# A decoder layer on eight cores: order of the first loads, norm products split over three engines, weight-ring places by release, and recurrences begun with the output projection

## What was changed

The first weight slot is issued at once (it waited for the sixth eighth of the first tile of x); slot 1 waits for the whole first tile, and the second tile of x waits for slot 1. The first FFN group of half 1 takes 4 slots tile by tile, not 3. Of most inner norms three of eight products (two in some) are made in another way: ScalarE multiplies x by the norm's weight before the sums are known, GpSimd multiplies by the root after; the first norm of half 1 keeps its products on VectorE but for one of its last tile. The final norm's shared products are done in this manner too, and on other tiles. A weight slot takes the place whose last reader comes first, not place s modulo 6. The recurrences of chunks 8 to 16 are woven into output projection and second FFN of half 0 together, with one slot more before a chunk's last step. One ready-made sum of the next half stands later in the projection of half 0.

```diff
@@ the planner @@
-OB_GATES, OB_XBC, OB_END, OB_LAST = (0, 1, 2, 3, 6, 7), (0, 1, 2, 3, 4, 5), (0, 1, 2, 3), tuple(range(8))
+OB_GATES, OB_XBC, OB_END, OB_LAST = (0, 1, 2, 3, 6, 7), (0, 1, 2, 3, 4, 5), (0, 1, 2, 3), (0, 1, 2, 3, 5, 7)
+def pooled(j, h, ti):
+    if (j, h) == (0, 0) or (j, h, ti) in ((2, 0, 1), (2, 1, 2)):
+        return (2, 5, 7), (0, 1, 2, 3)
+    if (j, h, ti) in ((1, 0, 1), (1, 1, 2)):
+        return (2, 5), (4, 5)
+    if (j, h) == (0, 1):
+        return ((5,), (3,)) if ti == 2 else ((), ())
+    return (2, 5, 7), (4, 5, 6, 7)
+def pooled_end(h, ti):
+    if h == 1 and ti in (1, 3):
+        return (1, 3, 5, 7), (4, 5, 6, 7)
+    if ti == 4:
+        return (1, 4), (4, 6)
+    return (), ()
-HEAD = [4, 3]
+HEAD = [4, 4]
-            part += [("DT", h), q[0], ("GA", h, ti), ("DU", h)] + nxt[:1] + [q[1]] + nxt[1:2]
+            part += [("DT", h), q[0], ("GA", h, ti), ("DU", h)] + nxt[:1] + [q[1]]
...
-            out.append(("DE", h))
+            out += nxt[1:2] + [("DE", h)]
...
-            [("mty", p), ("o4b", p)] + ld("v"), [("mtg", p)] + ld("g"), [("mix", p)]]
+            [("mty", p), ("o4b", p)] + ld("v"), [("mtg", p)] + ld("g")] + ([[]] if p in CHUNKS[1] else []) + [[("mix", p)]]
-    o += wo_units(0, lambda ti: norm(2, 0, ti))
-    u = ffn_units(1, 0, lambda ti: norm(2, 0, nA - 1) if ti == 0 else [], none)
+    u = wo_units(0, lambda ti: norm(2, 0, ti)) + ffn_units(1, 0, lambda ti: norm(2, 0, nA - 1) if ti == 0 else [], none)
     o += merge(u, rec_slots(1, 8))
+def places(slot_rel):
+    place, prev, turns = [], [], []
+    holds = [None] * NR
+    for s in range(len(slot_rel)):
+        b = min(range(NR), key=lambda k: (holds[k] is not None, 0 if holds[k] is None else slot_rel[holds[k]], k))
+        place.append(b)
+        prev.append(holds[b])
+        turns.append(1 + (turns[holds[b]] if holds[b] is not None else 0))
+        holds[b] = s
+    return place, prev, turns
@@ ScalarE @@
                 def squares(i, h, ti, dst, gcol):
...
                         act(dst(kc), xT[:, kc, gsl], AF.Square).then_inc(sem["ac"], 1)
+                        if kc in i["pooled"]:
+                            b, until, _ = i["pooled"][kc]
+                            if until:
+                                at.wait_ge(*until)
+                            at.wait_ge("pvg", 16)
+                            act(buf[b][:, 0:n], xT[:, kc, gsl], AF.Copy, scale=pv[:, gcol + kc:gcol + kc + 1]).then_inc(sem["ac"], 1)
...
-                def Y2(i, h, ti, kc):
-                    n = xtile(h, ti)[1]
-                    if i["pool"]:
-                        o = buf[i["ob"][0][0]][:, 0:n]
-                        at.wait_ge("pl", i["pl"] + 1)
-                        act(o, o, AF.Copy, scale=pv[:, PV_GF + kc:PV_GF + kc + 1]).then_inc(sem["ac"], 1)
@@ GpSimd @@
                     if s >= NR:
-                        at.wait_ge("pe", P.slot_rel[s - NR])
-                    elif s == 0:
-                        at.wait_ge("xk5", 16)
+                        at.wait_ge("pe", P.slot_rel[P.prev[s]])
+                    elif s == 1:
+                        at.wait_ge("xk7", 16)
                     elif s == 4:
                         at.wait_ge("x1", 16)
...
+                def N2(i, j, h, ti, kc):
+                    t0, n, gsl, xsl = xtile(h, ti)
+                    if i["pool"]:
+                        at.wait_ge("ac", max(i["pool"][2], i["rs"]))
+                        at.wait_ge("pe", max(i["sq"], i["xfree"]))
+                        tt(X[:, kc, xsl], buf[i["pool"][0]][:, 0:n], rstd[:, 0:n], ALU.mult).then_inc(sem["gx"], 1)
                 def Y2(i, h, ti, kc):
-                    t0, n, gsl, xsl = xtile(h, ti)
+                    n = xtile(h, ti)[1]
                     if i["pool"]:
-                        b, until = i["ob"][0]
-                        if until:
-                            at.wait_ge(*until)
-                        at.wait_ge("ac", i["rs"])
-                        at.wait_ge("dv", i["x"])
-                        tt(buf[b][:, 0:n], xT[:, kc, gsl], rstd[:, 0:n], ALU.mult).then_inc(sem["pl"], 1)
+                        o = buf[i["pool"][0]][:, 0:n]
+                        at.wait_ge("ac", max(i["pool"][2], i["rs"]))
+                        tt(o, o, rstd[:, 0:n], ALU.mult).then_inc(sem["gx"], 1)
@@ SyncE, loads of x @@
+                    if (h, ti) == (0, 1):
+                        at.wait_ge("w1", 16)
                     if (h, ti) != (0, 0):
                         c = xtile(h, ti)[2]
                         e.dma_start(out=xT[:, :, c], in_=xv[:, :, c]).then_inc(sem[n], 16)
```

More of the change, by code:

```diff
@@ L399, in make_order, with spread @@
     return o
-def spread(order, slots, first_use, last_use):
+def places(slot_rel):
[8 more added lines that the diff above has]
+    return place, prev, turns
+def spread(order, prev, first_use, last_use):
     freed = {}
-    for s in range(len(slots) - NR):
-        freed.setdefault(last_use[s], []).append(s + NR)
+    for s in range(NR, len(prev)):
+        freed.setdefault(last_use[prev[s]], []).append(s)
     out = [("WL", s) for s in range(NR)]
@@ L430, in __init__ @@
         self.dt_ready, self.dec_ready = {}, {}
-        c = dict(pe=0, ac=0, dv=0, pl=0)
-        turn = dict(ob=0, th=0, sc=0, pa=0)
+        c = dict(pe=0, ac=0, dv=0, pl=0, gx=0)
+        turn = dict(ob=0, th=0, sc=0, pa=0, gb=0)
         self.row_rel, self.room = {}, {}
@@ L441, in __init__ @@
         gread = 0
-        rread = ("dv", 0)
+        rread = {}
         y1pe = 0
@@ L483, in __init__ @@
                 i["xfree"] = max(xread[b] for b in cols_of(h, ti))
-                c["ac"] += 8
+                i["sq"], i["pooled"] = [], {}
+                kcs, bufs = pooled(*u[1:]) if k == "NS" else pooled_end(*u[1:])
+                for kc in range(8):
+                    c["ac"] += 1
+                    i["sq"].append(c["ac"])
+                    if kc in kcs:
+                        take(i, "gb" if k == "NS" else "ob", bufs, ("gx", c["gx"] + 1 + kcs.index(kc)))
+                        c["ac"] += 1
+                        i["pooled"][kc] = i["gb" if k == "NS" else "ob"][-1] + (c["ac"],)
             elif k in ("N1", "Y1"):
-                i["rstd"] = rread
-                i["sq"] = self.at[("NS" if k == "N1" else "YS",) + u[1:]]["ac"]
+                i["rstd"], rread = rread, {}
+                i["sq"] = self.at[("NS" if k == "N1" else "YS",) + u[1:]]["sq"]
                 self.bank_rel.append(("ac", c["ac"] + 1))
@@ L497, in __init__ @@
                 i["xfree"] = max(xread[b] for b in cols_of(h, ti))
-                c["dv"] += 1
-                rread = ("dv", c["dv"])
-                self.xn.setdefault((j, h, ti), []).append(c["dv"])
+                i["pool"] = self.at[("NS", j, h, ti)]["pooled"].get(kc)
+                by = "gx" if i["pool"] else "dv"
+                c[by] += 1
+                rread[by] = c[by]
+                self.xn.setdefault((j, h, ti), []).append((by, c[by]))
             elif k == "Y2":
@@ L504, in __init__ @@
                 i["x"] = self.xready[(h, ti, kc)]
-                take(i, "ob", OB_END if ti < NTILE[h] else OB_LAST, None)
-                i["pool"] = (h, ti) == (1, 1) or (ti == 4 and kc in (1, 4, 7))
+                i["pool"] = self.at[("YS", h, ti)]["pooled"].get(kc)
+                by = "gx" if i["pool"] else "dv"
                 if i["pool"]:
-                    c["pl"] += 1
-                    c["ac"] += 1
-                else:
-                    c["dv"] += 1
-                rread = ("pl", c["pl"]) if i["pool"] else ("dv", c["dv"])
+                    i["ob"] = [i["pool"][:2]]
+                else:
+                    take(i, "ob", OB_END if ti < NTILE[h] + 1 else OB_LAST, None)
+                c[by] += 1
+                rread[by] = c[by]
             elif k == "FA":
@@ L648, in __init__ @@
                 first_use.setdefault(s, u)
-        self.order = spread(self.order, self.slots, first_use, last_use)
+        self.place, self.prev, self.turns = places(self.slot_rel)
+        self.order = spread(self.order, self.prev, first_use, last_use)
         self.total = c
@@ L794, in build @@
         R2b, R3b = Rk[2][:].bitcast(BF16), Rk[3][:].bitcast(BF16)
-        names = ("consts pvg pvec wgk conv init onesb aexp pe ac dv pl stq stx stv stz stg "
+        names = ("consts pvg pvec wgk conv init onesb aexp pe ac dv pl gx stq stx stv stz stg "
                  "ldxc ldqkb ldz ldg lda ldv R gtm decT xsm xsb scT xdt xdtw t2 dST yi yx stm t1 ST STb tz "
@@ L819, in slotv @@
         def slotv(s):
-            return ring[:, (s % NR) * 2048:(s % NR + 1) * 2048]
+            return ring[:, P.place[s] * 2048:(P.place[s] + 1) * 2048]
         xsem = {(0, 0): "x0", (0, 1): "x1", (1, 0): "x2", (1, 1): "x3", (1, 2): "x4"}
@@ L846, in weights @@
                 def weights(s):
-                    at.wait_ge("w%d" % (s % NR), 16 * (s // NR + 1))
```

(55 more changed lines are left out.)

## What the kernel has to compute

```python
def _rms(x, w):
    out = xf * lax.rsqrt(jnp.mean(xf * xf, axis=-1, keepdims=True) + EPS) * w
# one layer (DEPTH = 1); D_MODEL 1024, D_FF 2816
x = x + 0.5 * _swiglu(_rms(x, g_ffn1), w_ffn1_in, w_ffn1_out)
z, xbc, dt, q, k, v, g, gk_lr = _split(_rms(x, g_mix) @ w_in, ...)
# SSD group: causal convolution of xbc, state recurrence over chunks, gated norm with silu(z)
# GLA group: gated linear attention over chunks, norm, silu(g)
mixed = concatenate([y, o]); x = x + mixed @ w_out
x = x + 0.5 * _swiglu(_rms(x, g_ffn2), w_ffn2_in, w_ffn2_out)
y = _rms(x, g_final)        # plus the new states of both groups
```

## The kernel as it stood

| | us |
|---|---|
| median of 3 runs (1476.36 to 1705.76) | 1476.69 |
| the profiled execution's own time | 1475.69 |
| its span, slowest core (all: 1463.1 to 1474.0) | 1474.0 |
| PE busy | 1368.5 (93%) |
| DVE busy | 869.2 (59%) |
| ACT busy | 528.8 (36%) |
| POOL busy | 344.8 (23%) |

### Its profile

The page is one execution under the profiler, slowest core; times in us unless marked ns, Lnnn a source line. Parts: engine busy times, 40 slices in busy tenths (PEclk is TensorE's granted clock), DMA queues, the critical chain, the costliest instruction groups (busy, mean ns, idle before and its releaser), DMA issues.

```text
span 1474.0 us, 25277 instructions; the slowest of 8 cores (1463.1 to 1474.0 us)
## 1 busy us (share of the span) xinstructions
PE 1368.5 (93%) x7789; PEld 723.4 (49%) x7789; DVE 869.2 (59%) x1640; ACT 528.8 (36%) x1236; POOL 344.8 (23%) x485
## 2 busy tenths in 40 slices
PE   3899999989779999999899998999999999999994
PEld 1344444334346666665445433454444555665663
DVE  1444454547458767776855647766677655454654
ACT  3201002468333233334567633342433432203024
POOL 1000010001224344443210313444444100100002
PEclk9899999999889999999999999999999999999998
DMA  8853543456857856564456753756563442644513
GB/s 182 222 84 64 81 72 62 86 131 153 183 131 204 217 110 128 124 120 94 90 145 151 182 115 82 148 132 128 130 133 76 73 74 47 105 82 77 121 40 129
DMA packets 107937, 173.60 MB, mean 118 GB/s; under 512 B 26376, under 2 KB 63264, under 8 KB 107808
## 3 DMA queue, kind: packets, MB, share of 16 engines
q0 software_dynamic: 26784, 86.16, 35.8%
q1 hardware_dynamic: 81024, 85.84, 18.8%
HBM read 219.95 MB, written 38.16 MB: 175 GB/s over the span
## 4 chain that ended last, share of the span: by engine, by line
PE 77%; DVE 8%; ACT 4%; issue 4%; DMA 4%; POOL 2%; SPq 0%; DVEq 0%; POOLq 0%; ACTq 0%
PE pd L839 73%; PE pr L839 3%; DVE b_xn L1350 2%; DMA b_x<-xT 2%; DVE b_buf L1350 2%; ACT b_buf L1092 1%; DMA zg_t<-b_buf 1%; ACT L1092 1%; POOL b_buf L1605 1%; ACT b_dec L1092 1%; DVE b_x L1350 1%; POOL b_bca L1605 1%; DMA b_ring<-wst 1%; DVE b_xdt L1347 1%; DVE b_mtok L1350 0%
## 5 line engine op out<-in xcount | busy, mean ns | idle before, releaser
L839 PE MATMUL pd<-b_xn,b_ring 128*128 128x384 bf16 (+2 forms) x4040 | 786.8, 353 | 37.0 <-DVE b_xn L1350 18.5
L839 PEld LDWEIGHTS pd<-b_xn,b_ring 128*128 128x128 bf16 (+1 forms) x4040 | 396.1, 99 | 398.9 <-issue 74.2
L839 PE MATMUL pd<-b_gT,b_ring 128*128 128x384 bf16 (+2 forms) x1800 | 339.3, 346 | 6.2 <-DVE b_x L1350 5.7
L1092 ACT ACTIVATE b_buf<-pd 128x384 f32<-128x384 f32 (+1 forms) x274 | 147.3, 540 | 527.3 <-PE pd L839 493.8
L1350 DVE SCALAR_TENSOR_TENSOR b_buf<-b_buf,pd 128x384 f32<-128x384 f32 (+1 forms) x220 | 133.5, 607 | 289.3 <-ACT b_buf L1092 288.9
L1615 POOL DMA_DIRECT2D b_ring<-wst x186 | 103.9, 559 | 764.8 <-PE pd L839 723.8
L839 PEld LDWEIGHTS pd<-b_gT,b_ring 128*128 128x128 bf16 x1800 | 173.8, 99 | 154.7 <-issue 13.2
L1350 DVE SCALAR_TENSOR_TENSOR b_x<-pd,b_x 128x384 f32<-128x384 f32 (+2 forms) x328 | 191.4, 597 | 85.3 <-PE pd L839 83.9
L1347 DVE TENSOR_TENSOR b_gT<-b_buf,pd 128x384 bf16<-128x384 f32 (+1 forms) x220 | 133.7, 608 | 50.5 <-PE pd L839 37.2
L1350 DVE SCALAR_TENSOR_TENSOR b_xn<-b_x,b_pv,b_rstd 128x384 bf16<-128x384 f32 (+1 forms) x120 | 83.5, 740 | 31.9 <-ACT b_rstd L1092 31.8
L839 PE MATMUL pd<-b_ring,b_xn 128*128 128x512 bf16 x408 | 97.5, 389 | 3.5 <-ACT b_buf L1092 3.5
(11 more groups left out here) (145 smaller groups left out, 1024.6 us busy)
## 6 DMA issues: line engine op xcount, KB each, us to landing
b_ring<-wst POOLq DMA_DIRECT2D x120, 512.0 KB, 6.9
b_ring<-wst POOLq DMA_DIRECT2D x32, 384.0 KB, 5.6
b_ring<-wst POOLq DMA_DIRECT2D x32, 320.0 KB, 4.7
zg_t<-b_buf SPq DMA_DIRECT2D x34, 256.0 KB, 4.1
b_bca<-acum_t SPq DMA_DIRECT2D x17, 512.0 KB, 6.1
b_qkb<-qkb_t SPq DMA_DIRECT2D x17, 384.0 KB, 5.6
b_x<-xT SPq DMA_DIRECT2D x3, 1536.0 KB, 17.5
b_xc<-xc_t SPq DMA_DIRECT2D x17, 256.0 KB, 4.4
```

The costliest lines, as they stand in the source:

```text
L839: return e.matmul(out, lhsT=lhsT, rhs=rhs, start=start, stop=stop)
L1092: return e.activation(out=out, in_=in_, func=func, **kw)
```

## Timing with the edit

New time over old: 1.0078, so slower.

| | before | changed |
|---|---|---|
| median of all runs, us | 1477.28 (5 runs) | 1489.44 (5 runs) |
| median of the undisturbed runs, us | 1477.0 (4 runs) | 1488.4 (4 runs) |
| ratio, 95% interval | | 1.0078 [1.0049, 1.0106] |
| profiled execution, its own time | 1475.69 | 1487.34 |
| its span, slowest core | 1474.0 (core 6) | 1485.8 (core 2) |

The changed kernel is 11.4 us slower, clear of the noise, though within 2%. In some executions of either kernel the cores of one die or both show a lower granted clock and the time is longer (up to 1706 us); every ratio, and every time given from here on, is of the other executions alone.

What follows compares the result with a forecast made beforehand. The prediction took TensorE as the bound, busy 1368.5 of 1474.0 us, with its idle time to be won. It summed 1476.7 - 8 - 7 - 4 - 3 = 1454.7, say 1455 us, range 1440 to 1468.

Steps and rivals of the forecast that it cites:

- Start: Kernel start: first tile of x loaded ahead of slots 1 to 3 and the second tile; 8 us won.
- End: Last tile: scaling ahead of the sums removes TensorE's wait of up to 7.2 us for the squares; 7 us won.
- Norms: TensorE's 18.5 us of waits for normalised tiles: three of eight products leave VectorE; 4 us won.
- Ring and early recurrences: Weight slots' places and earlier recurrences: 3 us won of 14.8 us ring waits and 7.2 us idle.
- The ring's part: Weight slots' places: an unsplit share of the 3 us, out of 14.8 us of ring waits.
- The strongest way to the other side: GpSimd's order delays weights at four norms by some 5 us each, start only reordered: about 1483 us; no own chance.

Runs made afterwards that it cites:

- the other repairs: Changed kernel with first tile's products on VectorE, second-half recurrences woven in late without the extra slot, last two tiles' products on VectorE: 1468.6 us, ratio 0.995.
- the experiment: Changed kernel with recurrences of chunks 8 to 16 still begun early, but the extra slot taken out: 1477.3 us, ratio 1.0006.

## Looking back

### Why the prediction was wrong, step by step

Forecast were 1455 us and a gain at every stage; the kernel became 11.4 us slower (1477.0 to 1488.4 us, ratio 1.0078 [1.0049, 1.0106]). The main cause is the order within the engines' queues, and two places cost about 11 us each. One is the start, where the second tile of x now waits for a weight slot: the first FFN of half 0 ended at 283.4 us, not 271.7 (medians of the cores), and with the loads and the first tile's norm products as before it ended at 273.3. The other is one empty slot in the planner: with it alone taken out, the time fell from 1488.4 to 1477.3 us. The slot was meant as distance ahead of a chunk's last step; in fact it puts the transposes of that step directly ahead of steps of the next chunk that write the same PSUM buffer, and these wait for ScalarE's copy out of it, 10.1 us in 8 pieces on the slowest core (1.3 us in one piece without the slot).

1. Start, forecast 8 us won. Wrong in sign, and the step that failed is the reading of a row. The chain of waits showed a load of x from 5.30 to 31.18 us, and I took it for the first tile. It was the second: ScalarE had the first tile's root done at 16.4 us and began the second's squares at 30.95. The row of 38.49 us, which I took for the first full matmul stretch, was the eight sums of the second tile's norm. The busy time spoke against my reading too, as TensorE was already busy 14.09 us ahead of 36 us, and its first 32 weight matmuls began at 22.5 us. So what the end of the start hung on was the second tile, and the change holds just that load back behind a weight slot, until 37 us. Giving the first loads their former waits, on top of the other repairs, took 8 us off (1468.6 to 1461.0 us). Besides, GpSimd, which works in the list's order, met the issue of slot 4 ahead of its three products, and TensorE stood 18.0 us; with those products on VectorE the time was 4 us less (1488.4 to 1484.0 us, at the edge of the noise), not 18, because the late tile was the next stop: TensorE then stood 14.22 us for it. The Trainium skill, page "Perfetto Trace Analysis", section "Tensor Engine Instruction (MATMUL, LD_WEIGHTS)", says of the execution queues that those of VectorE, ScalarE and GpSimd are strictly first in, first out; the trace agrees, with the 19.39 us stop of GpSimd at one DMA issue and its products behind it.

2. End, forecast 7 us won by scaling ahead of the sums. It measured nothing: from the last update of a 384-token tile to the end the kernel took 30.1 us before and 30.3 us after. The old wait did go: on core 2 TensorE had stood 7.16 us for the squares. But the scaled copy needs an output buffer, and it now stands in ScalarE's list between the squares, so it hands a store's latency to them: 6.12 us of idle ScalarE in one piece. I had looked at what the copy waited for before and not at what its new place must wait for. With the last two tiles' products all on VectorE the time fell by 8 us (to 1480.5 us) and this last stage to 23.0 us, so the forecast 7 us were there once nothing in the last tiles waited for a store.

3. Norms, forecast 4 us. At best the order of size was right, and no run isolates it. TensorE's wait for VectorE's products fell by 3.2 us (18.5 to 15.3 us), but 1.6 us of new waits for GpSimd's products came, besides the 18.0 us of the first tile, and two long stages with such norms in them gained nothing and 0.9 us (372.0 us before and after, from the first update of half 1's first FFN to that of half 0's output projection; 295.5 and 294.6 us, from half 0's second FFN to the last tiles). The split is not free: a shared product takes GpSimd 1.3 us, and a VectorE product of the same norm that meets one in time takes longer. Over the eight cores the median of such a VectorE product is 883 ns for 384 tokens and 1642 ns for 512, and 612 and 743 ns for those that meet none, the same as before the change (612 and 746 ns). The Trainium skill, page "SBUF — State Buffer", section "SBUF: two separate sides", says that a VectorE operation with two SBUF inputs and a GpSimd operation that reads SBUF lock each other out of a shared port pair; the trace agrees, by these medians.

4. Ring and early recurrences, forecast 3 us together. The early begin with the slot cost 12 us, without it nothing: 7.7 us more idle at the begin, where ScalarE waits 13.38 us for a load issued just before and keeps the norm's squares back, against 11.3 us less behind it, where each chunk's steps have more room. I had booked the wider room and put nothing against the slot, which the diff showed. A chunk had ten steps, and the next chunk starts eight steps later, so the last step fell on the next chunk's second; with the slot it falls on the third, where the products stand that write the same buffer. In my own expectation of the experiment I still got this wrong: I counted 10.1 us of waits against 6.9 on its inputs, and had missed that the 6.9 do not come back once the slots are wider. The ring's part went better than forecast: TensorE's waits on weights, 14.8 us before, are gone from the changed kernel's list, though 7.7 us of them were the first slots' loads and gave way to worse waits at the start.

5. The strongest way to the other side named GpSimd's order as the risk, at 1483 us. The mechanism was real, but at one place (the first tile, 18.0 us); the delayed weights at four norms did not come: no wait of TensorE on a weight load stands in the list after the change. That its 1483 us lie near the measured 1488 us is luck, since the larger part came from the slot and the held-back tile.

With all four places put back, what is left of the change (shared products of the other norms, ring places by release, four slots tile by tile in half 1, scaling before the sums in the final norm, the later sum) makes the kernel 15 us faster than before, 1461.0 against 1476.4 us, ratio 0.9903 [0.9875, 0.993]. So losses of some 27 us (1488.4 to 1461.0 us) stood over a gain of some 15. By stage the gain is 9 us between the two halves' first FFNs (192.0 to 183.1 us, medians of the cores) and 7 us at the end (30.1 to 23.1 us); the start is 1.6 us longer. Between the FFNs a wait of 5.36 us on a weight slot at 393.8 us is gone, but waits of 6.3 us for other products of VectorE came in its place, so the ring alone does not explain the 9 us: in the changed kernel TensorE idles 3.7 us less there, and the other 5 us are shorter busy time at a higher granted clock (core 2). Which part of the change earned them wasn't tried; nor was the early begin without the slot on top of the best kernel, or with its loads issued earlier.

### What to carry to other kernels

Place every moved instruction in the list of its engine and write down what it now waits for, then ask who stands behind it. Three of the stops here (18.0 us behind a DMA issue, 6.12 us behind a store, 13.38 us behind a load) fell on instructions that had nothing to do with the wait, and the fourth (0.91 us per chunk behind a copy) on products that shared only a buffer with the step moved ahead of them. In a software pipeline, shift a step only after checking which step of the next round it lands on and whether they share a buffer. Before a load's order is changed, settle from two views which load is the one on the path.

### What the runs showed of the hardware that was not expected

- A GpSimd product of 128x512 out of two f32 inputs took 1282 ns and one of 128x384 took 1305 ns (medians, core 2; 990 to 1385 ns for the smaller), so the smaller was hardly faster. VectorE's products of the same norms took 883 ns (128x384) and 1642 ns (128x512) when such a product ran at the same time, and 612 and 743 ns when none did (medians over eight cores of the changed kernel).
- Short stops of TensorE came with a lower granted clock behind them. From 990 to 1040 us the changed kernel idled 4.2 us on core 2 (of it 1.8 for the copy of the mixed block and 1.9 for another product), at a granted clock of 0.96 and 0.97; without the slot it idled 0, at 1.00. Behind the 1.9 us stop, sixteen 128x512 matmuls took 5.30 us at a granted clock of 0.67; sixteen of the same form at 982 us took 3.62 us at 1.00.
